# A transformer trunk whose residual stream is kept token-major instead of feature-major

### What does this kernel compute?

```python
x = layer_norm(DN_ALPHA * x + 0.5 * swiglu(x, w_ffn_in[layer, 0], w_ffn_out[layer, 0]), ln_g[layer, 0], ln_b[layer, 0])
y = mixer(x, ...)      # layer 0: pooling and gated token mixing; layer 1: compressed, selected and window attention
x = layer_norm(DN_ALPHA * x + y, ln_g[layer, 1], ln_b[layer, 1])
x = layer_norm(DN_ALPHA * x + 0.5 * swiglu(x, w_ffn_in[layer, 1], w_ffn_out[layer, 1]), ln_g[layer, 2], ln_b[layer, 2])

def layer_norm(x, g, b):
    mu = jnp.mean(x, -1, keepdims=True)
    var = jnp.mean(jnp.square(x - mu), -1, keepdims=True)
    return (x - mu) * lax.rsqrt(var + LN_EPS) * g + b

def swiglu(x, w_in, w_out):
    gate, up = jnp.split(x @ w_in, 2, axis=-1)
    return (jax.nn.silu(gate) * up) @ w_out
```

### Which lines change?

The residual stream is kept as rows, `yr`: 128 tokens on the partitions, five tiles of tokens (the last has the 64 decode tokens), 1024 features along a row. The down projections and the output projections of the mixers take a tile of tokens as the stationary operand and stream 512 features of weights, in two passes over the features (`p`). For the decode tile, the high and the low part of the 64 tokens lie side by side in one 128-wide stationary operand. The sums of a layer norm are taken along the rows by VectorE (`bn_stats`), tile by tile in the order 0, 1, 2, 4, 3, and gain and bias are loaded as rows. Each normed tile is turned by TensorE into `x_hi` and `x_lo` (`turn_tile`, `x_high`, `x_low`). The next stage begins with `lead`: its first two weight blocks are applied to the first 288 tokens, with the turns of tiles 4 and 3 in between, and then to the other 288. The first layer's mixer projections and the gate columns of the second layer's mixer are done in the three split products in place of plain fp32 matmuls. The turn of the result at the end falls away, and the strided loads of gain and bias at the start too; the tables load later. The first loads of weights no longer wait for the tokens.

```diff
+            def gain_bias(ln):
+                for src, dst in ((ln_g, gain), (ln_b, bias)):
+                    sp.dma_start(dst, src[ln // 3, ln % 3:ln % 3 + 1].broadcast_to([P, DM])).then_inc(gb_in, 16)
...
+                    for u in range(2 * DN):
+                        n = n0 + FH + u
+                        ring_free(sp, n - RING)
+                        p, k0 = u // DN, u % DN * 4
+                        ks = min(4, FH - k0)
+                        full = ks if h == 0 or k0 + ks < FH else ks - 1
+                        v = ring[:, n % RING, :].rearrange("p (k n) -> p k n", n=512)
+                        r0 = (h * FH + k0) * P
+                        c0 = p * 512
+                        parts = [(v[:, 0:full], w2[r0:r0 + full * P, c0:c0 + 512].rearrange("(k p) n -> p k n", p=P))]
+                        if full < ks:
+                            parts.append((v[0:FL, full], w2[r0 + full * P:FF, c0:c0 + 512]))
+                        for dst, src in parts:
+                            sp.dma_start(dst, src).then_inc(ring_full[n % RING], 64 // len(parts))
...
+            def high(F, n, w=RB):
+                act.wait_ge(ring_full[n % RING], full_at(n))
+                if F >= 2:
+                    act.wait_ge(blk_done, BLK_OF[F - 2] + 1)
+                act.activation(w_sp[:, F % 2, 0, 0:w], ring[:, n % RING, 0:w], ACT.Copy).then_inc(hi_ready, 1)
...
+            def x_high(x, i):
+                b = x * (TT + 1) + ORDER.index(i)
+                act.wait_ge(xt_psum, b + 1)
+                xs = x_hi[:, :, tok(i)].rearrange("p (a k) t -> p a k t", a=2)
+                for a in range(2) if i == 3 else [slice(0, 2)]:
+                    ins = act.activation(xs[:, a], turned(i)[:, a], ACT.Copy)
+                ins.then_inc(xh_ready, 1)
...
+            def norm(ln, x, eps, after=None, early=False):
+                def root(i):
+                    act.wait_ge(var_ready, ln * (TT + 1) + ORDER.index(i) + 1)
+                    n = rows(i)
+                    act.activation(nrm[0:n, i, 2:3], nrm[0:n, i, 1:2], ACT.Sqrt, bias=eps[0:n]).then_inc(std_ready, 1)
+                if early:
+                    high_lead(after, 0)
+                    high_lead(after, 1)
+                root(0)
+                root(1)
                 if after is not None:
+                    x_high(x, 0)
+                root(2)
                 if after is not None:
+                    x_high(x, 1)
+                if after is not None and not early:
+                    high_lead(after, 0)
+                root(4)
+                if after is not None:
+                    x_high(x, 2)
+                    if not early:
+                        high_lead(after, 1)
+                root(3)
+                if after is not None:
+                    x_high(x, 4)
+                    x_high(x, 3)
+            one, four = C("eps")[:, 0:1], C("eps")[:, 1:2]
...
+            def x_low(x, i):
+                dve.wait_ge(xh_ready, x * (TT + 1) + ORDER.index(i) + 1)
+                xs = [t[:, :, tok(i)].rearrange("p (a k) t -> p a k t", a=2) for t in (x_lo, x_hi)]
+                for a in range(2) if i == 3 else [slice(0, 2)]:
+                    ins = dve.tensor_tensor(xs[0][:, a], turned(i)[:, a], xs[1][:, a].bitcast(F32), ALU.subtract)
+                ins.then_inc(xl_ready, 1)
+            def tile_add(name, c, p, i, scale, order=range(TT + 1)):
+                at = list(order).index(i)
+                if at < TT:
+                    dve.wait_ge(tile_sum, 4 * (DOWN_OF[name] + c) + at + 1)
+                else:
+                    dve.wait_ge(blk_done, last_block(name, c) + 1)
+                out = tile_bank(i, p)
+                if name[0] == "f" and i == TT:
+                    step(dve.tensor_tensor(res(i, p), res(i, p), out[TS:P], ALU.add) if scale is None else
+                         dve.scalar_tensor_tensor(res(i, p), res(i, p), scale, out[TS:P], ALU.mult, ALU.add))
+                    scale = None
+                out = out[0:rows(i)]
+                if scale is None:
+                    dve.tensor_tensor(res(i, p), res(i, p), out, ALU.add).then_inc(tile_free, 1)
+                else:
+                    dve.scalar_tensor_tensor(res(i, p), res(i, p), scale, out, ALU.mult, ALU.add).then_inc(tile_free, 1)
+            def tile_stats(name, c, p, i, scale, order=range(TT + 1)):
+                tile_add(name, c, p, i, scale, order)
+                dve.wait_ge(tile_free, 5 * (DOWN_OF[name] + c) + list(order).index(i) + 1)
+                step(dve.bn_stats(nstat[0:rows(i), i, p, :], res(i, p)))
+            def norm(ln, name, c, x, scale=None):
+                def main(i):
+                    n = rows(i)
+                    tile_stats(name, c, 1, i, scale, ORDER)
+                    dve.bn_aggr(nrm[0:n, i, 0:2], nstat[0:n, i, :, :]).then_inc(var_ready, 1)
+                    dve.wait_ge(var_ready, ln * (TT + 1) + ORDER.index(i) + 1)
+                    step(dve.scalar_tensor_tensor(res(i), res(i), nrm[0:n, i, 0:1], gain[0:n], ALU.subtract, ALU.mult))
+                    dve.wait_ge(std_ready, ln * (TT + 1) + ORDER.index(i) + 1)
+                    step(dve.reciprocal(nrm[0:n, i, 3:4], nrm[0:n, i, 2:3]))
+                    dve.scalar_tensor_tensor(res(i), res(i), nrm[0:n, i, 3:4], bias[0:n], ALU.mult, ALU.add)\
+                        .then_inc(z_norm, 1)
+                dve.wait_ge(gb_in, 2 * 16 * (ln + 1))
+                for at, i in enumerate(ORDER):
+                    main(i)
+                    if x is not None and at > 0:
+                        x_low(x, ORDER[at - 1])
+                if x is not None:
+                    x_low(x, ORDER[TT])
...
+                        dve.tensor_tensor(hv(h_hi[0:n, j, :]), gate, up, ALU.mult)
+                        dve.wait_ge(h_ready, c + j + 1)
+                        dve.tensor_tensor(hv(h_tmp[0:n]), gate, up, ALU.mult).then_inc(gu_free, 1)
+                        dve.wait_ge(gu_free, c + j + 3)
+                        dve.tensor_tensor(h_sp[0:n, j, TS:], h_tmp[0:n, TP:], h_sp[0:n, j, 0:TS].bitcast(F32), ALU.subtract)
+                        dve.tensor_tensor(h_lo[0:n, j, :], h_tmp[0:n, 0:TP], h_hi[0:n, j, 0:TP].bitcast(F32), ALU.subtract)\
+                            .then_inc(h_ready, 1)
+                    for i in range(TT + 1):
+                        if h == 0:
+                            tile_add(name, 0, 0, i, 2 * ALPHA)
+                        else:
+                            tile_stats(name, 2, 0, i, None)
...
+            def turn_tile(x, i):
+                b = x * (TT + 1)
+                if x == 0:
+                    pe.wait_ge(x_in[i], 16)
+                else:
+                    pe.wait_ge(z_norm, (x - 1) * (TT + 1) + ORDER.index(i) + 1)
+                if i == 2:
+                    pe.wait_ge(xl_ready, b + 1)
+                elif i == TT:
+                    pe.wait_ge(xl_ready, b + 2)
+                elif i == 3:
+                    pe.wait_ge(xl_ready, b + 3)
+                for k in range(DK):
+                    last = pe.transpose(turned(i)[:, k // 4, k % 4, :], res(i)[:, k * P:(k + 1) * P], ident[0:rows(i), 0:rows(i)])
+                last.then_inc(xt_psum, 1)
+            def lead(F, x, each=None, freed=0):
+                b = x * (TT + 1)
+                for c in range(2):
+                    cols = slice(c * TH, (c + 1) * TH)
+                    if c == 1:
+                        pe.wait_ge(xh_ready, b + 5)
+                        pe.wait_ge(xl_ready, b + 4)
+                    else:
+                        pe.wait_ge(xh_ready, b + 3)
+                        pe.wait_ge(xl_ready, b + 2)
+                    for u in range(2):
+                        hi, lo = by_two(F + u)
+                        pe.wait_ge(hi_ready, F + u + 1)
+                        if c == 0 and u == 1:
+                            pe.wait_ge(tile_free, freed)
+                            pe.wait_ge(xl_ready, b + 3)
+                        if c == 1 and u == 1:
+                            pe.wait_ge(xl_ready, b + 5)
+                        for o in range(2):
+                            for k in range(DK):
+                                pe.matmul(halves(2 * u + o)[:, c], hi[:, k, o, :], x_hi[:, k, cols], start=k == 0, stop=False)
+                        pe.wait_ge(lo_ready, F + u + 1)
+                        for o in range(2):
+                            for k in range(DK):
+                                pe.matmul(halves(2 * u + o)[:, c], lo[:, k, o, :], x_hi[:, k, cols], start=False, stop=False)
+                        if c == 0:
+                            turn_tile(x, TT if u == 0 else 3)
+                    if c == 0:
+                        pe.wait_ge(xl_ready, b + 3)
+                    else:
+                        pe.wait_ge(xl_ready, b + 5)
+                    for u in range(2):
+                        hi, lo = by_two(F + u)
+                        for o in range(2):
```

(185 more changed lines are left out.)

703 lines of the change are left out of this document (223 added, 480 removed).

### What did one profiled run look like?

The page is one execution under the profiler, slowest core; times in us unless marked ns, Lnnn a source line. Parts: engine busy times, 40 slices in busy tenths (PEclk is TensorE's granted clock), DMA queues, the critical chain, the costliest instruction groups (busy, mean ns, idle before and its releaser), DMA issues.

```text
span 3236.3 us, 55753 instructions
## 1 busy us (share of the span) xinstructions
PE 3071.3 (95%) x23756; PEld 2809.4 (87%) x23756; DVE 1244.0 (38%) x2515; ACT 971.0 (30%) x1564; POOL 929.8 (29%) x487
## 2 busy tenths in 40 slices
PE   6999999899999999999999799999999988999997
PEld 6999997689999999999899547888878866899997
DVE  3111242431112512114202567777777752311125
ACT  1211120031112311112311554555555551321212
POOL 2333320024343243343432442111111110233331
PEclk9999999999999999999997799999999999999998
DMA  7223221122322232324224102555555572223320
GB/s 151 66 84 92 58 90 54 54 78 66 96 80 67 74 87 63 104 58 95 66 72 155 56 1 96 192 216 192 195 209 208 208 201 72 74 68 89 84 68 29
DMA packets 365906, 329.32 MB, mean 102 GB/s; under 512 B 60469, under 2 KB 345397, under 8 KB 347920
## 3 DMA queue, kind: packets, MB, share of 16 engines
q1 hardware_dynamic: 322264, 180.59, 20.2%
q0 software_dynamic: 21216, 139.89, 12.2%
q10 hardware_dynamic: 22240, 6.17, 0.9%
HBM read 320.39 MB, written 14.58 MB: 104 GB/s over the span
## 4 chain that ended last, share of the span: by engine, by line
PE 84%; DVE 7%; issue 3%; DMA 3%; ACT 2%; POOL 1%; DVEq 0%; POOLq 0%; ACTq 0%
PE psum L1795 57%; PE psum L2077 3%; PE psum L2044 3%; PE psum L2079 3%; PE psum L2078 3%; PE psum L2265 2%; DMA big<-in_cache_l_slc_kv,idx 2%; PE psum L2245 2%; PE psum L2157 1%; PE psum L2179 1%; DVE w_room L1565 1%; PE psum L2128 1%; PE psum L2307 1%; DVE ch_lo L1406 1%; PE psum L1789 1%
## 5 line engine op out<-in xcount | busy, mean ns | idle before, releaser
L651 POOL TENSOR_TENSOR w_sp<-ring,w_sp 128x2048 fp32r<-128x2048 f32 (+2 forms) x162 | 678.4, 4188 | 1335.5 <-ACT w_sp L843 1055.6
L1795 PE MATMUL psum<-x_hi,w_sp 128*128 128x288 f32 x5888 | 1027.1, 297 | 30.8 <-POOL w_sp L651 15.9
L1795 PEld LDWEIGHTS psum<-x_hi,w_sp 128*128 128x128 f32 x5888 | 868.5, 190 | 38.4 <-ACT x_hi L928 11.0
L1795 PE MATMUL psum<-x_lo,w_sp 128*128 128x288 f32 x2944 | 621.5, 296 | 0.0
L1795 PE MATMUL psum<-h_hi,w_sp 128*128 128x288 f32 (+1 forms) x2816 | 502.0, 298 | 0.0
L1795 PEld LDWEIGHTS psum<-x_lo,w_sp 128*128 128x128 f32 x2944 | 472.1, 189 | 0.0
L1795 PEld LDWEIGHTS psum<-h_hi,w_sp 128*128 128x128 f32 (+1 forms) x2816 | 416.5, 188 | 10.5 <-issue 10.1
L843 ACT ACTIVATE w_sp<-ring 128x2048 fp32r<-128x2048 f32 (+1 forms) x162 | 275.5, 1701 | 445.4 <-PE psum L1795 406.7
L1246 DVE TENSOR_TENSOR h_hi<-act_tmp,psum 128x576 f32 (+1 forms) x88 | 66.4, 754 | 870.4 <-ACT act_tmp L882 870.4
L2077 PE MATMUL psum<-ch_hi,w_hi 128*128 128x256 f32 (+1 forms) x1056 | 322.8, 306 | 6.1 <-DVE ch_lo L1406 6.1
L882 ACT ACTIVATE act_tmp<-psum 128x576 f32<-128x576 f32 x88 | 57.3, 651 | 861.3 <-PE psum L1795 861.3
(11 more groups left out here) (276 smaller groups left out, 3402.1 us busy)
## 6 DMA issues: line engine op xcount, KB each, us to landing
ring<-in_w_ffn_in SPq DMA_DIRECT2D x168, 512.0 KB
ring<-in_w_ffn_out SPq DMA_DIRECT2D x32, 640.0 KB
ring<-in_w_ffn_out SPq DMA_DIRECT2D x32, 384.0 KB
ring<-in_w_ffn_out SPq DMA_DIRECT2D x32, 320.0 KB
extras<-in_cache_l_win_kv SPq DMA_DIRECT2D x8, 1024.0 KB, 6.4
out<-in_cache_l_win_kv SPq DMA_DIRECT2D x1, 8064.0 KB
ring<-in_w_in_even SPq DMA_DIRECT2D x6, 1024.0 KB
ring<-in_w_in_odd SPq DMA_DIRECT2D x6, 1024.0 KB
```

The costliest lines, as they stand in the source:

```text
L651: pool.tensor_tensor(w_sp[:, u % 2, 1, 0:w], ring[:, slot, 0:w], w_sp[:, u % 2, 0, 0:w].bitcast(F32), ALU.subtract).then_inc(lo_ready, 1)
L1795: last = pe.matmul(out[:, c], lhsT, rhs[:, c * TH:(c + 1) * TH], start=start, stop=stop)
```

### What were the times without the change?

| what | value |
|---|---|
| time, median of 3 runs | 3246.24 us (3245.65 to 3249.65) |
| the profiled execution, span | 3236.3 us |
| TensorE (PE) busy | 3071.3 us, 95% of the span |
| TensorE weight loads (PEld) busy | 2809.4 us, 87% |
| VectorE (DVE) busy | 1244.0 us, 38% |
| ScalarE (ACT) busy | 971.0 us, 30% |
| GpSimd (POOL) busy | 929.8 us, 29% |
| chain of waits, TensorE's share | 84% (line L1795, the halves of 288 tokens: 57%) |
| chain of waits, other shares | DVE 7%, issue 3%, DMA 3%, ACT 2%, POOL 1% |

### Faster or slower?

New time over old: 0.991, so faster.

The kernel after takes 3217.86 us (median of 4 runs, 3216.66 to 3219.59), the kernel before beside it 3247.86 us: 30 us less, ratio 0.991, 95% interval 0.9896 to 0.9923. The forecast of 3170 us (76 us less) with its range of 3135 to 3212 was too low.

The account below looks back on a forecast made before the run. The prediction took TensorE to bound the kernel where the change acts. Its terms, -6 + 12 - 38 - 15 - 24 - 5, summed to -76 us, giving 3170 us, range 3135 to 3212.

Parts of the forecast that it names:

- Wide matmuls: Down projections: 1056 matmuls of 288 become 616 of 512 columns at about 228 ns, 142 to 140 us per network; four save 6.
- The plain fp32 ones: Two output projections: 128 matmuls of 493 ns become 80 of about 870, 6 us more each, 12 in all.
- Five boundaries save 38 us: Between stages: 18 us are lost at a boundary before the change, 11 stay, so five boundaries save 38 us.
- The five turns: At a boundary: five tiles turned at about 1.1 us for eight transposes each, 5 us of the 11 that stay.
- The wait for the third block: Behind the lead: both weight slots free only at its end; the split (1.7 and 4.2 us) idles TensorE about 4 us per stage.
- VectorE needs about 6 us per tile: Norm at a boundary: this work runs behind remaining down matmuls and the lead, leaving 1 to 2 us of waiting.
- The first mixer saves 15 us: First mixer in three split products: 6.45 against 7.9 us per 128 features, some 15 us net saved.
- The start, 5 us: Kernel start: limited by loads, gains about 5 us.
- The end, 24 us: After the last down matmul, 35.3 us before: loses the turn and the norm of all tiles at once, 24 us less.

### Why was the prediction wrong?

The direction was right and the size was not: 30 us instead of 76. The main cause of the measured gain is the two ends of the kernel, 13.6 us at the start and 21.7 at the end by the traces. The main cause of what is missing is that the boundaries between the stages, where half of the gain was forecast, gave nothing: the one boundary that lies between two networks, and can be read by itself, went with its network from 437.3 to 440.8 us, and the stretch with the first mixer and two boundaries gained 3 us instead of some 24. With the three dearest waits shortened together (two by reordering TensorE's work, one by leaving out a part of GpSimd's), the kernel took 3149.4 us. That lies below the forecast, but does not bear out its sum: it takes away waits that the forecast had left in, and work that the result needs.

**Wide matmuls: right.** The forecast took 228 ns for a split matmul of 512 columns, and they start 0.225 to 0.23 us apart (from 288 to 512 columns 0.42 ns a column, the upper of the two values that the forecast worked from). So the new layout itself was neutral: 616 of them take what 1056 of 288 columns took. In the fourth network the two runs of down matmuls take 69.9 and 73.8 us where they took 70.3 and 73.1, so the 6 us that four networks were to save did not come. The plain fp32 ones were forecast at 0.87 us and take 0.90, which adds 9 us per output projection and not 6.

**Five boundaries save 38 us: wrong, the step that failed.** Of the 18 us that a boundary lost before, 11 were to stay. Between the second and third network it loses 440.8 - 417.5 = 23 (2064 matmuls at 134.4 ns and 616 at 227.5 make 417.5). The five turns were right, at 0.87 us per full tile. The following terms were too small or absent:

- *The wait for the third block*, forecast at 4 us, is 5.3 in three networks and 6.7 in the second network and both mixers. The lead (the first two weight blocks, applied together) frees both weight slots within 2.1 us of each other, so ScalarE's 1.9 us and GpSimd's 4.6 us stand bare but for those 2.1. The forecast had taken 1.7 and 4.2 us, means over blocks of several sizes. With the 64 products of the high part ahead of the low part's 32, the kernel took 3182.1 us, 36 less. It was the dearest of the three losses.
- *The clock behind a wait* was not in the forecast. After TensorE stands for these 5.3 us the granted clock is at 0.50 (1.2 GHz), and the first 23 matmuls of the third block take 5.5 us, 2.4 more than at the full clock. Filling the wait with idle products, with the wait itself left as it was, gave 3208.1 us: some 10 of the 36 us are clock. The kernel before had kept TensorE turning with such products in its norms (3.0 us of them at 1112.2); the change took them out.
- *VectorE beside GpSimd* was not in the forecast. "VectorE needs about 6 us per tile" holds for a tile that is alone, but the change lets GpSimd split the next stage's weights while VectorE norms tile 4. Two passes of 1.28 us then took 2.93 and 5.66, each ending about 1.1 us after a GpSimd split had ended. So TensorE waited 3.0 us for tile 4 in three boundaries, where 1 to 2 us of waiting had been allowed for, and the next 16 matmuls of the lead took 4.2 us instead of 2.3, at the half clock. With GpSimd's two splits cut to 64 columns in four stages, the rest of them left out, both passes took 1.27 us and the kernel 3203.0, 15 less. The kernel before held GpSimd back: its first split until the variances were known (1110.8 us), its second until the norm was done (1132.2). The Trainium skill, "SBUF — State Buffer", section "SBUF: two separate sides", says that a VectorE operation with two operands in SBUF and a GpSimd operation that reads SBUF share one port pair, which the first to start holds for its whole instruction. This trace agrees for the first pass, which began 2.7 us into GpSimd's 4.6 us split and ended 1.09 us behind it, while two additions that read one operand from PSUM kept their 0.69 and 0.68 us beside the same split. The second pass is recorded as starting 0.02 us ahead of the split and waited all the same; which of the two held the ports first, the trace does not show.

**The first mixer saves 15 us: wrong in its limit.** TensorE did finish its projections sooner (at 552.4 us where it was 582.9), but behind them VectorE works 34 us without a pause, from 541.5 to 575.8 us, and TensorE waits for its end: 23.4 us where it was 7.3. That chain starts with the first finished tile, and the new loop, one weight block over all tiles, finished the first tile late: at 541.5 where it was 555.2, no more than the 13.6 us that the start had gained. With the loop turned round, tile by tile, the chain began at 532.2 and the kernel took 3206.6 us, 11 less.

**The start, 5 us: right in direction, too small.** It was put down to the bandwidth of loads. Most of it is ScalarE's queue: the strided load of the bias held it from 5.5 to 22.3 us, and the page table's behind it from 33 to 57. With gain and bias loaded elsewhere, and the kernel before otherwise unchanged, the third block's matmuls began at 56.95 instead of 66.36 us; the kernel after begins them at 52.72. The last 4.2 us of that were not taken apart.

**The end, 24 us: right.** The traces show 21.7 (from 35.0 to 13.3 us behind the last down matmul).

What stays open: the kernel before varies by 18 us from run to run, and only one quick execution of it was traced, so some 10 of the 30 us cannot be assigned to a stretch. The stretch from the third to the fourth network, which holds the attention, took 10.6 us longer in the profiled execution after, and no run took it apart. The traces show one new wait in it, of 9.5 us:

```profile
1762.59 0.44 PE L2121 MATMUL psum<-ch_hi,w_hi 128*128 128x128 f32 x1 [9.47 <-DVE ch_lo L1397]
```

Before, TensorE did not wait there. In the kernel after it turns the gates of the second mixer behind a run of 13.8 us of other matmuls, ScalarE reads them at 1753.2, and only then does it begin to split the attention's weights, at 1753.5; before, it began at 1747.5, ahead of the same run (1750.8). This would be a loss that the change brought with it, but the order is read from the traces and was not tested. Another 4.5 us lie in the attention itself (930.6 to 935.1 us), which the change does not touch; the rest of the stretch got some 3 us shorter.

### What carries over to other kernels?

When a stage is begun early on two weight blocks at once, ask when the third can be ready: two slots that come free together leave its whole preparation bare, unless the part that is ready first is multiplied first. A wait that some engine was given on purpose, or idle products in a norm, may guard a shared resource or the clock; before such a thing is dropped, look at what will run side by side then. And a producer that got faster gains only as much as its first finished piece comes earlier, where a serial chain feeds on the pieces.

### What did the hardware show?

- Split matmuls with a weight load each start 134.4 ns apart at 288 columns, 121.9 at 256 and 227.5 at 512: about 14 ns more than the columns take at the full clock (2.4 GHz, 0.417 ns each), at all three widths.
- The two row passes of VectorE did not slow down in proportion beside GpSimd: each ended 1.1 us after GpSimd's instruction, and GpSimd's split kept its 4.6 us.
- The strided load of the bias (24 KB), issued on ScalarE's queue right behind the gain's of the same size, held ScalarE for 16.8 us; the gain's had taken 0.46. Issued on the weight loads' queue at 58 us, the same two held that queue for 1.05 and 4.83 us, so the hold is not a fixed cost of the load.
